# Last expert of two routed layers: sample rows' down product placed ahead of the prompts' one, and layer 0's last stores awaited one stage later

**Profile.** How to read it: one execution, slowest core, us unless ns; L and a number is a source line. 1 busy time by engine, 2 the same in 40 slices (tenths; PEclk the granted TensorE clock), 3 DMA queues, 4 the chain that set the end, 5 groups by cost and what they waited for, 6 DMA issues and landing times. The chain is left out here.

```text
span 2163.5 us, 27642 instructions
## 1 busy us (share of the span) xinstructions
PE 2020.7 (93%) x11531; PEld 1430.6 (66%) x11531; DVE 862.8 (40%) x1810; ACT 470.4 (22%) x928; POOL 155.7 (7%) x149
## 2 busy tenths in 40 slices
PE   5999999979999999999799999995997499999998
PEld 2777877755666665443687878782443487878785
DVE  2245455355666664338222222223647522222221
ACT  1222222236655563113000000001232100000000
POOL 0000000000000000001101111101010101111110
PEclk8999999989999999998899999997998699999999
DMA  9201101167444323843868878767121887878782
GB/s 354 98 25 49 55 31 42 32 129 273 175 171 171 130 98 123 281 159 146 306 219 281 283 277 287 266 195 252 63 117 59 287 306 274 291 269 295 266 278 61
DMA packets 159149, 404.29 MB, mean 187 GB/s; under 512 B 12617, under 2 KB 30736, under 8 KB 152882
## 3 DMA queue, kind: packets, MB, share of 16 engines
q1 hardware_dynamic: 142370, 344.30, 44.4%
q0 software_dynamic: 16656, 58.24, 9.3%
HBM read 339.46 MB, written 63.05 MB: 186 GB/s over the span
## 5 line engine op out<-in xcount | busy, mean ns | idle before, releaser
L1992 PE MATMUL experts_gu<-experts_h_t,shared_w_gate 128*128 128x160 f32 x2048 | 302.5, 301 | 4.1 <-issue 4.1
L1992 PEld LDWEIGHTS experts_gu<-experts_h_t,shared_w_gate 128*128 128x128 f32 x2048 | 288.8, 192 | 19.2 <-issue 19.2
L1992 PE MATMUL experts_gu<-experts_h_t,shared_w_up 128*128 128x160 f32 x2048 | 299.1, 299 | 0.0
L1992 PEld LDWEIGHTS experts_gu<-experts_h_t,shared_w_up 128*128 128x128 f32 x2048 | 285.1, 190 | 0.0
L2068 DVE TENSOR_TENSOR experts_hid<-experts_act,experts_gu 128x160 f32<-128x160 f32 x128 | 41.1, 321 | 478.1 <-ACT experts_act L2057 478.1
L2016 PE MATMUL experts_dn<-shared_w_down,experts_hid 128*128 128x512 f32 x512 | 225.8, 594 | 0.0
L524 PE MATMUL proj_cv<-proj_h_t,proj_w_in 128*128 128x256 f32 x960 | 217.2, 381 | 2.6 <-DVE proj_h_t L729 2.6
L2057 ACT ACTIVATE experts_act<-experts_gu 128x160 f32<-128x160 f32 x128 | 39.0, 304 | 811.9 <-PE experts_gu L1992 811.9
L524 PEld LDWEIGHTS proj_cv<-proj_h_t,proj_w_in 128*128 128x128 f32 x960 | 180.7, 191 | 28.4 <-issue 4.7
L2016 PEld LDWEIGHTS experts_dn<-shared_w_down,experts_hid 128*128 128x128 f32 x512 | 94.7, 190 | 113.8 <-issue 113.8
L1017 PE MATMUL attn_sc<-attn_keys_s,attn_q_s 96*128 96x512 f32 (+1 forms) x384 | 155.0, 540 | 3.8 <-DVE attn_pr_t L1150 2.8
(11 more groups left out here) (413 smaller groups left out, 2106.4 us busy)
## 6 DMA issues: line engine op xcount, KB each, us to landing
shared_w_gate<-w_gate_l SPq DMA_DIRECT2D x32, 2048.0 KB, 9.5
shared_w_up<-w_up_l SPq DMA_DIRECT2D x32, 2048.0 KB, 17.2
shared_w_down<-w_down_l SPq DMA_DIRECT2D x32, 2048.0 KB, 22.4
attn_w_mod<-w_mod_l SPq DMA_DIRECT2D x40, 1024.0 KB, 6.5
proj_w_in<-w_in_l SPq DMA_DIRECT2D x3, 2048.0 KB, 19.4
proj_x<-x POOLq DMA_DIRECT2D x10, 512.0 KB, 3.9
shared_w_down<-x SPq DMA_DIRECT2D x10, 512.0 KB, 4.5
layer_room_a<-w_mod_l SPq DMA_DIRECT2D x4, 1024.0 KB, 10.2
```

The lines of the kernel that those rows point to most:

```text
L1992: last = pe.matmul(gu[j % 2][:, m * SLOTS:(m + 1) * SLOTS], w[u][:, k, j * P:(j + 1) * P], h_t[u][:, k, :], start=(k == 0), stop=(k == KD ...
```

**Timings so far.**

| what | value |
|---|---|
| time, median of 3 runs | 2166.57 us (2166.1 to 2166.69) |
| the profiled execution: its own time | 2165.29 us |
| its span in the trace | 2163.5 us |
| granted TensorE clock, mean | 0.963 |
| PE busy | 2020.7 us (93%) |
| VectorE / ScalarE / GpSimd busy | 862.8 / 470.4 / 155.7 us |
| layer 0's expert stage ends, layer 1's first stage begins | 1492.69 us |
| first matmul of layer 1's first stage | 1510.47 us |
| last VectorE operation of the program | 2153.74 to 2154.43 us |

**Reference program.**

```python
def expert_choice_ffn(x, w_router, w_gate, w_up, w_down):
    t = x.reshape(b * n, d)
    cap = CAPACITY_FACTOR * (b * n) // N_EXPERTS
    aff = jax.nn.softmax(jnp.einsum('td,de->te', t, w_router).astype(jnp.float32), axis=-1)
    g, idx = lax.top_k(aff.T, cap)
    xe = t[idx]
    hid = jax.nn.silu(jnp.einsum('ecd,edf->ecf', xe, w_gate)) * jnp.einsum('ecd,edf->ecf', xe, w_up)
    ye = jnp.einsum('ecf,efd->ecd', hid, w_down) * g[..., None].astype(x.dtype)
    return jnp.zeros_like(t).at[idx.reshape(-1)].add(ye.reshape(-1, d)).reshape(b, n, d)
```

**Patch.** In the last expert of both layers the sample rows' down product and its scaling stand ahead of the prompts' ones. In layer 0 SyncE no longer waits for the two stores of prompt rows at the end of the expert stage. Their semaphore now belongs to the program, and three places of the next stage wait for it: SyncE before it loads prompt rows, GpSimd before it gathers prompt rows, and VectorE before it first writes into the buffer that the stores read. Layer 1 keeps its wait.

```diff
+        self.rows_out = s.sem("rows_out")
...
+        rows_out = per.rows_out if room else s.sem("rows_out")
...
                     sp.dma_start(t["x1"][0][n * P:(n + 1) * P, :], prompt_rows[:, n, :]).then_inc(rows_out, 16)
-                sp.wait_ge(rows_out, 16 * PT)
+                if room is None:
+                    sp.wait_ge(rows_out, 16 * PT)
...
+                    if e == NE - 1:
+                        down_sample(e)
                     if ends_batch(e):
                         down_prompt(e // BATCH)
-                    down_sample(e)
+                    if e < NE - 1:
+                        down_sample(e)
                 add_up_rows()
...
+                    if e == NE - 1:
+                        for half in range(2):
+                            rows_sample(e, half)
                     for half in range(2):
                         if ends_batch(e):
                             rows_prompt(e // BATCH, half)
-                    for half in range(2):
-                        rows_sample(e, half)
+                    if e < NE - 1:
+                        for half in range(2):
+                            rows_sample(e, half)
... (fourier_and_choice, SyncE)
                 for q in range(2, PAIRS):
                     x_load(q)
+                sp.wait_ge(per.rows_out, 16 * PT)
                 x_load(0)
... (fourier_and_choice, GpSimd)
                 for q in ORDER:
+                    if q == 0:
+                        pool.wait_ge(per.rows_out, 16 * PT)
... (fourier_and_choice, VectorE)
                 dve.wait_ge(edge_ready, 1)
+                dve.wait_ge(per.rows_out, 16 * PT)
                 for i, q in enumerate(ORDER):
```

More of the change, by code:

```diff
@@ L1860, in experts @@
         token_in, rows_in, place_ready, places_ready = s.sem("token_in"), s.sem("rows_in"), s.sem("place_ready"), s.sem("places_ready")
-        sums_full, rows_ready, rows_out = s.sem("sums_full"), s.sem("rows_ready"), s.sem("rows_out")
+        sums_full, rows_ready = s.sem("sums_full"), s.sem("rows_ready")
+        rows_out = per.rows_out if room else s.sem("rows_out")
         def ends_batch(e):
```

**Estimate beforehand.** The prediction took DMA waits to bound layer 0's end and TensorE the rest. Layer 0 gains 5.3 - 2.4 = 2.9 us and layer 1 0.3 us, in sum 3.2 us: 2163.4 us expected, within 2160.8 to 2165.8.

**Effect.** Run time stayed within half a per cent, down by 0.32%.

The change made the kernel faster: 2156.6 us against 2166.23 us (medians of seven executions each, 9.6 us apart). The ratio of the runs is 0.9968 with a 95% interval from 0.9957 to 0.9978; it is not the quotient of the two medians, and gives 6.9 us (4.8 to 9.3).

What follows compares the result with a forecast made beforehand.

Steps and rivals of the forecast that it cites:

- SyncE's 5.3 us for the prompt rows' stores: Layer 0's end: SyncE's wait for the prompt rows' stores, 5.3 us, is removed by the change.
- the 1.8 us behind it: Layer 0's end: after the store wait SyncE waits 1.8 us until all engines have met.
- the sample rows' scatter lands about as late: Layer 0's end: the scatter issued at 1481.90 lands about as late as the stores, so both must leave the end.
- the term for layer 1's end: Layer 1's end: store wait stays, chain 1.0 us longer, stores free of the scatter 1.3 us; gain 0.3 us.
- the chain of additions longer by 1.0 us: Both layers' ends: TensorE's sums wait for the prompts' last scaling, 0.75 us, and its hand-overs, about 1.0 us.
- the stores landing sooner once the scatter is out of their way: Layer 1's end: the last stores no longer share the DMA engines with the scatter, put at 1.3 us.
- The collision of the early scatter with the table loads: Layer 0's end: early scatter meets table and prompt-row loads, delays rows 2 to 3 us; additions end some 2.4 us later.
- the scatter, issued early, lands in time: Layer 0's end: with the order turned the scatter goes out near 1474.9 instead of 1481.90 and should land in time.
- the case without a collision: Layer 0's end: if the early scatter does not delay the loads, layer 0 gains 4.3 us instead of 2.9.
- The sum: Whole kernel: gains at the ends of layer 0 (2.9 us) and layer 1 (0.3 us), in sum 3.2 us.
- TensorE keeps the gain: Rest of the kernel: TensorE is the limit there, so the 3.2 us gained at the two ends is kept.
- The sign: Whole kernel: faster by 3.2 us; chances 0.27 over 0.2% faster, 0.71 within 0.2%, 0.02 over 0.2% slower.

**Why the prediction was wrong.**

**It priced the wrong wait.** The prediction read SyncE's 5.3 us for the prompt rows' stores as what could be saved at layer 0's end, and the 1.8 us behind it as the time in which all engines meet. It did say that the sample rows' scatter lands about as late and had to leave the end too, and that much held. But it put the time from the scatter's landing to the stage's end at nothing. In fact GpSimd, which waits for the last expert's sample scatter, ended the stage in both layers of the kernel before, 4.3 us after that scatter's landing. With only the store wait moved the time did not change (2165.23 us against 2165.96), and layer 0's end took 25.5 us instead of 26.0. With only the order of the down products turned the kernel took 2156.04 us, as fast as with the whole change (2156.6). The order is the cause of the gain; the moved wait adds 0.65 us to it in layer 0, by one execution each, and without the order nothing that the times show.

**The step that failed most is the term for layer 1's end.** It was put at 0.3 us and measured 3.87 us. Its parts: the chain of additions longer by 1.0 us, as forecast (1.05 measured); the stores landing sooner once the scatter is out of their way, put at 1.3 us, where it was 2.9 us (the wait fell from 5.2 to 2.3 us); and the wait of 2.3 us behind the stores, put at no change, which fell to 0.2 us. This last wait stood in the trace of the kernel before, at layer 1's end and, as 1.8 us, at layer 0's. A meeting of engines costs 0.2 us here when nobody is late; with the last scatter left out of the kernel before, it was 0.2 us at both ends. So 1.8 and 2.3 us were a question (who comes last?) and were taken for a constant. That the scatter lands late was said for layer 0 and not carried over to layer 1, where it was issued 1.4 us before the stores and kept GpSimd back in the same way.

**The collision of the early scatter with the table loads fell on the scatter, not on the loads.** The prediction let the scatter delay the prompt rows by 2 to 3 us and took 1.4 us off layer 0 for that. The rows' load landed 11.9 us after its issue instead of 11.5, and in the kernels with only the wait moved and with the last scatter left out it took 11.6 or 11.7; the first addition no longer waited for it. (The tables ahead of it are 3.2 MB by the sizes of their issues, not 2.6.) The scatter itself landed in 9.4 us instead of 6.5. The Trainium skill's page "DMA: Bandwidth & Descriptors" (Queues, rings and completion order) says that each DMA engine goes round between the queues that have work, a packet at a time. The trace agrees that two queues at work hold each other up, by the landings of 9.4 us beside the loads and 6.2 us in layer 1 without them; the turns packet by packet no row here shows. Which of the two is hurt, the landings alone tell. That the scatter was hurt did cost something, and here a second step of the prediction failed, that the scatter, issued early, lands in time. It went out 8.1 us after the first down product, as forecast (8.2), but landed at 17.5 us and still ended the stage, at 21.75 us. With the scatter left out of the changed kernel, layer 0's end took 20.10 us. An estimate from these rows: with a landing in 6.5 us GpSimd would have been through at 8.1 + 6.5 + 4.3 = 18.9 us, before SyncE.

**Layer 0's 4.24 us are near the 4.3 that the prediction named for the case without a collision, but the reason was another.** Its sum was a wait of 5.3 us gone and about 1.0 us added on the chain of additions. What happened is that the scatter landed at 17.5 us of the stretch instead of 21.7 us (1481.9 - 1464.38 and 1488.4 - 1466.70), 4.2 us sooner, and the end followed it. Neither term of the sum set the end after the change: the chain of additions was 1.06 us longer and was not last, and there was a collision. The agreement is chance.

**The sum.** The two ends gained 4.24 + 3.87 = 8.1 us, against 2.9 + 0.3 = 3.2 forecast. That TensorE keeps the gain held: layer 1's experts took 426.0 and 426.3 us. Of the profiled executions' difference of 7.7 us, 2.3 us more come from ahead of the change and 2.5 us less from layer 1's first stage, and neither goes with the change. The 2.5 us go with TensorE's granted clock, 0.84 against 0.94 between 60 and 80 us of that stage. 8.1 us lies inside the interval of the measured ratio (4.8 to 9.3 us).

**The sign was right, and the size of one term.** The additional 1.0 us on the chain of additions was taken from the scaling of 0.75 us and its hand-overs, and measured 1.05 and 1.06 us at the two ends.

**What to carry to other kernels.**

Where several waits meet at a stage's end, ask of each engine when it arrives, not only of the one whose wait is longest: a wait of 1.8 us for "the other engines" after a wait of 5.3 us for DMAs means that these DMAs were not last. Issue early what the slowest path to the end depends on, here the scatter that GpSimd issues and awaits, even if that makes the chain of additions 1 us longer. And take a scatter out of the window in which the last stores run: with it there the wait for the stores was 5.2 us, without it 2.3.

**What the runs showed of the hardware.**

GpSimd, whose last act in the stage is to wait for its own scatter, reached the stage's end about 4 us after the scatter's landing, while SyncE, waiting on the same semaphore, went on at the landing (2.6 us after its last issue, where the landing lay 2.7 us after it): with only that wait moved from GpSimd to SyncE the two ends of the kernel before took 23.96 and 25.08 us instead of 25.99 and 27.37. The duration of a scatter's row in the timeline, 1.54 us, tells neither of the two. The Trainium skill's page "Perfetto Trace Analysis" (DMA Instruction — SWDGE (GPSIMD)) says that such a row ends when the descriptors are written, not when the data has moved; the trace agrees, with 1.54 us in the row and 6.0 to 9.5 us to the landing. What GpSimd does between the landing and its arrival stays open. A meeting of the engines took 0.2 us where nobody came late. And over seven executions the length of layer 1's first stage went with the clock that TensorE was granted between its 60th and 80th us: 217.4 to 218.0 us at 0.93 or 0.94, 219.8 to 220.8 us at 0.81 to 0.84.
